# Evicting both dense tiles of a chunk from PSUM together, 512 columns at a time

### Which function is being tuned?

```python
def conv_ffn(h, w_up, conv_w, conv_b, w_down):
    u = h @ w_up                                   # 256x1024 @ 1024x5632
    up = jnp.pad(u, ((0, 0), (CONV_WIDTH - 1, 0), (0, 0)))
    c = conv_b
    for k in range(CONV_WIDTH):                    # 3 taps
        c = c + conv_w[k] * up[:, k:k + s]
    a, val = jnp.split(c, 2, axis=-1)
    return (jax.nn.gelu(a, approximate=True) * val) @ w_down

def _swiglu(h, w_gate, w_up, w_down):
    return (jax.nn.silu(h @ w_gate) * (h @ w_up)) @ w_down
```

### What does the change do?

Tiles get a place (0 to 3) that starts at an even number for each run of chunks, the eight banks become one PSUM tensor, and both tiles of a chunk are copied by one 128x512 activation and added by one 128x512 operation. The lists of ScalarE and VectorE are reordered around them. In the attention's input stage, both FFNs and most of the mixer's input stage the pair form is used; the gates, the compression and the mix tiles keep the single form.

```diff
+    def before(self, t):
+        return max((x for x in range(max(t - 6, 0), t) if self.place[x] == self.place[t]), default=-1)
...
+        def low_pair(t, scale=1.0):
+            x, y = PLAN.place[t], bank_of(t)
+            act.wait_ge(sum_ready, t + 2)
+            if t in EXTRA:
+                act.wait_ge(tile_out, PLAN.before(t + 1) + 1)
+            f(low[:, x:x + 2, :], psum[:, y:y + 2, S:2 * S], ACT.Copy, scale=scale).then_inc(low_ready, 2)
...
# ScalarE, convolutional FFN
             for j, (c, t) in enumerate(p["up"]):
                 s = j % 2
+                split_to(c + 3, 0)
+                if j:
+                    act.wait_ge(conv_ready, 44 * L + 2 * j)
+                    y = CB[:, 1 - s, 0, :]
+                    f(y, y, ACT.Gelu_apprx_tanh).then_inc(act_ready, 1)
+                split_to(c + 3)
+                low_pair(t)
                 for n in range(2):
-                    low_copy(t + n)
-                    split_to(c + 3, n)
-                    if n == 0 and j:
-                        act.wait_ge(conv_ready, 44 * L + 2 * j)
-                        y = CB[:, 1 - s, 0, :]
-                        f(y, y, ACT.Gelu_apprx_tanh).then_inc(act_ready, 1)
-                for n in range(2):
-                    act.wait_ge(tile_out, t + n + 1)
+                    act.wait_ge(tile_out, t + 2)
...
# ScalarE, the other FFNs
                 for j, (c, t) in enumerate(p["up"][k]):
-                    for n in range(2):
-                        low_copy(t + n)
+                    low_pair(t)
                     split_to(c + 3, 0)
-                    act.wait_ge(tile_out, t + 1)
+                    act.wait_ge(tile_out, t + 2)
...
+        def pair_sum(t, dst, scale=1.0):
+            x, y = PLAN.place[t], bank_of(t)
+            dve.wait_ge(low_ready, t + 2)
+            if scale == 1.0:
+                v.tensor_tensor(dst, psum[:, y:y + 2, 0:S], low[:, x:x + 2, :], ALU.add).then_inc(tile_out, 2)
...
# VectorE, convolutional FFN
             for j, (c, t) in enumerate(p["up"]):
                 if j:
                     conv(j - 1)
-                for n in range(2):
-                    if j >= 2:
-                        dve.wait_ge(conv_ready, 44 * L + 2 * j - 2)
-                    tile_sum(t + n, UB[:, j % 2, n, 2:S + 2])
-                    split_to(c + 3, n)
+                split_to(c + 3, 0)
+                if j >= 2:
+                    dve.wait_ge(conv_ready, 44 * L + 2 * j - 2)
+                pair_sum(t, UB[:, j % 2, :, 2:S + 2])
+                split_to(c + 3)
...
# TensorE
             if t >= 4:
-                pe.wait_ge(tile_out, t - 3)
+                pe.wait_ge(tile_out, PLAN.before(t) + 1)
```

More of the change, by code:

```diff
@@ L94, in __init__ @@
         self.size, self.free, self.loads = [], [], []
+        self.place, self.cursor = [], 0
         self.one = [self.first_block() for _ in range(DEPTH)]
@@ L103, in wide @@
         self.chunks, self.tiles = c + 1, t + tiles
+        for _ in range(tiles):
+            self.place.append(self.cursor % 4)
+            self.cursor += 1
         self.size.append(size)
@@ L130, in token_major, with align @@
                     last=(done(n - 1, 0), done(n - 1, 1)))
+    def align(self):
+        self.cursor += self.cursor % 2
+    def before(self, t):
+        return max((x for x in range(max(t - 6, 0), t) if self.place[x] == self.place[t]), default=-1)
     def up(self):
+        self.align()
         return [self.wide(2) for _ in range(KF)]
@@ L287, in build @@
     PC = U1[:, 15, :].rearrange("p (b h c) -> p b h c", b=2, h=8)
-    bank = [ctx.enter_context(nc.psum_tensor(f"bank{n}", [P, 512], F32)) for n in range(8)]
+    psum = ctx.enter_context(nc.psum_tensor("psum", [P, 8, 512], F32))
+    bank = [psum[:, n, :] for n in range(8)]
     def C(name):
@@ L406, in mix_order, with bank_of @@
         return [(0, 0), (1, 0), (0, 1), (1, 1)] if x == 0 else [(0, 0), (0, 1), (1, 0), (1, 1)]
+    def bank_of(t):
+        return EXTRA[t] if t in EXTRA else PLACED.get(t, PLAN.place[t])
     def tile_bank(t):
-        return bank[EXTRA[t] if t in EXTRA else PLACED.get(t, t % 4)]
+        return bank[bank_of(t)]
     def gate_place(j):
@@ L429, in z_bank @@
     def z_bank(h):
-        y = PLAN.two[0]["in"][-1][1] % 4
+        y = PLAN.place[PLAN.two[0]["in"][-1][1]]
         x = 2 - y
@@ L614, in low_copy @@
             if t in EXTRA:
-                act.wait_ge(tile_out, t - 3)
-            f(low[:, t % 4, 0:n], tile_bank(t)[:, n:2 * n], ACT.Copy, scale=scale).then_inc(low_ready, 1)
+                act.wait_ge(tile_out, PLAN.before(t) + 1)
+            f(low[:, PLAN.place[t], 0:n], tile_bank(t)[:, n:2 * n], ACT.Copy, scale=scale).then_inc(low_ready, 1)
+        def low_pair(t, scale=1.0):
[4 more added lines that the diff above has]
+            f(low[:, x:x + 2, :], psum[:, y:y + 2, S:2 * S], ACT.Copy, scale=scale).then_inc(low_ready, 2)
         def square(src, th, k):
@@ L701, in _ @@
         split_to(2, 0)
-        for t in range(2):
-            low_copy(t)
+        low_pair(0)
         split_to(2)
@@ L721, in _ @@
                     act.wait_ge(sum_ready, t + 1)
-                    f(low[0:4 * N_CMP, t % 4, 0:P], tile_bank(t)[0:4 * N_CMP, P:2 * P], ACT.Copy).then_inc(low_ready, 1)
+                    f(low[0:4 * N_CMP, PLAN.place[t], 0:P], tile_bank(t)[0:4 * N_CMP, P:2 * P], ACT.Copy).then_inc(low_ready, 1)
                 elif c == 8:
@@ L731, in _ @@
                     t = p["early"][(c - 9) // 2][1] if c > 8 else t0 + 2 * c
-                    if t:
+                    if c > 8:
                         low_copy(t)
                         low_copy(t + 1)
+                    elif t:
+                        low_pair(t)
                 if early:
@@ L918, in _ @@
                     split_to(c + 3)
[L919 to L925, removed]
+                if n < 7:
+                    low_pair(t, SCALE if n < 2 else 1.0)
+                else:
+                    logs(0)
+                    low_copy(t)
+                    logs(1)
+                    sticks(0)
+                    logs(2)
+                    low_copy(t + 1)
                 if n == 4:
@@ L962, in tile_sum @@
         def tile_sum(t, dst, n=S, scale=1.0):
-            b = t % 4
+            b = PLAN.place[t]
             dve.wait_ge(low_ready, t + 1)
@@ L969, in tile_sum @@
                 v.scalar_tensor_tensor(dst, tile_bank(t)[:, 0:n], scale, low[:, b, 0:n], ALU.mult, ALU.add).then_inc(tile_out, 1)
+        def pair_sum(t, dst, scale=1.0):
[3 more added lines that the diff above has]
+                v.tensor_tensor(dst, psum[:, y:y + 2, 0:S], low[:, x:x + 2, :], ALU.add).then_inc(tile_out, 2)
+            else:
+                v.scalar_tensor_tensor(dst, psum[:, y:y + 2, 0:S], scale, low[:, x:x + 2, :], ALU.mult, ALU.add).then_inc(tile_out, 2)
         def bias(n, th, which, factor):
@@ L1080, in _ @@
         split_to(2, 0)
-        for t in range(2):
-            tile_sum(t, U1[:, PLACE[t], :])
+        pair_sum(0, U1[:, QA:QA + 2, :])
         split_to(2)
@@ L1139, in _ @@
                     cmp_lo(c - 7)
[L1140 to L1143, removed]
+                if c < 6:
+                    if t0 + c:
+                        pair_sum(t0 + 2 * c, U1[:, PLACE[2 * c]:PLACE[2 * c] + 2, :])
+                elif c == 8:
+                    tile_sum(t0 + 12, U1[:, KW, :])
                 elif c in (9, 11):
@@ L1152, in _ @@
                     r = slice(0, 4 * N_CMP)
-                    v.tensor_tensor(HE[r, n, :], tile_bank(t)[r, 0:P], low[r, t % 4, 0:P], ALU.add).then_inc(tile_out, 1)
+                    v.tensor_tensor(HE[r, n, :], tile_bank(t)[r, 0:P], low[r, PLAN.place[t], 0:P], ALU.add).then_inc(tile_out, 1)
                     split_to(c0 + c + 3)
@@ L1357, in _ @@
                     split_to(c + 3)
[L1358 to L1368, removed]
+                if n < 7:
+                    pair_sum(t, U2[:, 2 * PANELS[n]:2 * PANELS[n] + 2, :], SCALE if n < 2 else 1.0)
+                else:
+                    clamped(0)
+                    clamped(1)
+                    tile_sum(t, U2[:, 2 * PANELS[n], :])
+                    softplus(0)
+                    clamped(2)
+                    clamped(3)
+                    softplus(1)
+                    softplus(2)
+                    tile_sum(t + 1, U2[:, 2 * PANELS[n] + 1, :])
             for h in range(3, 8):
@@ L1597, in enter @@
                         if dh == 0 and t + m >= 4 and t + m not in EXTRA:
-                            pe.wait_ge(tile_out, t + m - 3)
+                            pe.wait_ge(tile_out, PLAN.before(t + m) + 1)
                         out_ = tile_bank(t + m)[:, :].rearrange("p (x t) -> p x t", x=2)[:, :, 0:P]
```

### What does the profiler show before the change?

How to read it: one execution, slowest core, us unless ns; L and a number is a source line. 1 busy time by engine, 2 the same in 40 slices (tenths; PEclk the granted TensorE clock), 3 DMA queues, 4 the chain that set the end, 5 groups by cost and what they waited for, 6 DMA issues and landing times.

```text
span 1697.7 us, 26081 instructions
## 1 busy us (share of the span) xinstructions
PE 1681.8 (99%) x9714; PEld 1441.0 (85%) x9714; DVE 1217.0 (72%) x1832; ACT 1030.9 (61%) x1933; POOL 694.6 (41%) x672
## 2 busy tenths in 40 slices
PE   8999999999999999999999999999999999999998
PEld 7868888889868988889888978888898888788887
DVE  7977799958868799957664757665576647576663
ACT  5687666645786766655553657554565536575543
POOL 4154166602046176506660052673066600517640
PEclk9999999999999999999999999999999999999999
DMA  8925486576807676649656636866496665357662
GB/s 242 240 72 159 135 234 192 174 223 174 208 20 207 162 204 185 214 146 248 188 185 223 202 96 155 227 177 217 142 244 182 190 227 190 108 143 218 186 211 75
DMA packets 416352, 306.70 MB, mean 181 GB/s; under 512 B 10179, under 2 KB 369013, under 8 KB 416226
## 3 DMA queue, kind: packets, MB, share of 16 engines
q1 hardware_dynamic: 415536, 304.51, 61.7%
q0 software_dynamic: 688, 0.53, 0.1%
q10 hardware_dynamic: 2, 0.00, 0.0%
HBM read 303.95 MB, written 1.05 MB: 180 GB/s over the span
## 4 chain that ended last, share of the span: by engine, by line
PE 92%; DVE 4%; ACT 1%; DMA 1%; POOL 1%; issue 1%; SPq 0%; DVEq 0%; POOLq 0%
PE bank L1537 33%; PE bank L1540 16%; PE bank L1651 9%; PE bank L1652 9%; PE bank L1653 9%; PE bank L1603 3%; PE bank L1614 3%; PE bank L1611 3%; DVE whl L959 1%; DMA raw<-in_w_in 1%; PE bank L1584 1%; PE bank L1855 1%; PE bank L1825 1%; DVE PB L1215 1%; PE bank L1573 1%; PE bank L1575 1%
## 5 line engine op out<-in xcount | busy, mean ns | idle before, releaser
L959 DVE TENSOR_TENSOR whl<-raw,whl 128x1024 fp32r<-128x1024 f32 (+2 forms) x572 | 738.8, 1315 | 171.7 <-ACT whl L593 167.1
L1537 PE MATMUL bank<-hsA,whl 128*128 128x512 f32 x2384 | 762.9, 397 | 0.7 <-DVE U L969 0.6
L593 ACT ACTIVATE whl<-raw 128x1024 fp32r<-128x1024 f32 (+2 forms) x572 | 575.4, 1029 | 161.6 <-PE bank L1653 103.9
L1540 PEld LDWEIGHTS bank<-hsA,whl 128*128 128x128 f32 x2384 | 447.9, 188 | 101.4
L1540 PE MATMUL bank<-hsA,whl 128*128 128x256 f32 x2384 | 473.0, 278 | 0.0
L1537 PEld LDWEIGHTS bank<-hsA,whl 128*128 128x128 f32 x2384 | 369.3, 189 | 6.0 <-issue 3.2
L593 ACT ACTIVATE low<-bank 128x256 f32<-128x256 f32 x390 | 145.6, 379 | 274.9 <-PE bank L1537 255.3
L1402 POOL TENSOR_TENSOR HB<-CB,UB 128x256 f32<-128x256 f32 x88 | 123.7, 1405 | 337.9 <-ACT CB L596 337.2
L1651 PE MATMUL bank<-whl,hid 128*128 128x512 f32 x528 | 205.9, 390 | 0.0
L1653 PE MATMUL bank<-whl,hid 128*128 128x512 f32 x528 | 205.4, 389 | 0.0
L1652 PE MATMUL bank<-whl,hid 128*128 128x512 f32 x528 | 205.4, 389 | 0.0
(11 more groups left out here) (227 smaller groups left out, 2033.1 us busy)
## 6 DMA issues: line engine op xcount, KB each, us to landing
raw<-in_ffn_w_up SPq DMA_DIRECT2D x176, 512.0 KB, 5.3
raw<-in_ffn_w_down SPq DMA_DIRECT2D x120, 512.0 KB, 4.6
raw<-in_w_in SPq DMA_DIRECT2D x96, 512.0 KB, 6.3
raw<-in_ffn_w_gate SPq DMA_DIRECT2D x88, 512.0 KB, 4.1
raw<-in_w_out SPq DMA_DIRECT2D x32, 512.0 KB, 4.7
raw<-in_ffn_w_down SPq DMA_DIRECT2D x24, 256.0 KB, 3.0
G<-in_norm_g SPq DMA_DIRECT2D x12, 512.0 KB, 8.1
raw<-in_cmp_w SPq DMA_DIRECT2D x8, 512.0 KB, 5.9
```

The costliest lines, as they stand in the source:

```text
L593: return nc.scalar.activation(out_, in_, func, **kw)
L959: v.tensor_tensor(wlo[c_ % RING][:, x:y], raw[:, c_ % RAW, x:y], whi[c_ % RING][:, x:y].bitcast(F32), ALU.subtract)\
L1537: return mm(out_[:, 0:2 * n], whi[slot][:, at:at + P], rhs[:, 0:2 * n], start=x == 0, stop=False, **g32)
L1540: return mm(out_[:, n:2 * n], wlo[slot][:, at:at + P], rhs[:, 0:n], start=False, stop=False, **g32)
```

### What were the times without the change?

| what | value |
|---|---|
| median of 3 runs | 1699.01 us (1698.98 to 1699.31) |
| span of the profiled execution | 1697.7 us |
| PE (TensorE matmul) busy | 1681.8 us, 99% |
| DVE (VectorE) busy | 1217.0 us, 72% |
| ACT (ScalarE) busy | 1030.9 us, 61% |
| POOL (GpSimd) busy | 694.6 us, 41% |
| copies to `low`, 128x256, x390 | 145.6 us, 379 ns each |
| additions to `UB`, 128x256, x264 | 108.8 us, 416 ns each |
| chain of waits: PE / DVE / ACT | 92% / 4% / 1% |

### What did the forecast say?

VectorE was taken to set the pace in the convolutional FFN, its round growing from 5.70 to 6.55 us. 0.85 us over about 42 rounds is 36 us, taken as 30 us: 1728 us, range 1716 to 1739 us.

### What happened to the run time?

New time over old: 1.0067, so slower.

| | before | changed |
|---|---|---|
| median | 1699.01 us (1698.53 to 1699.31) | 1710.53 us (1709.69 to 1710.99) |
| ratio | | 1.0067 (1.0057 to 1.0078) |
| span of the profiled execution | 1697.7 us | 1708.8 us |
| DVE busy | 1217.0 us | 1174.1 us |
| ACT busy | 1030.9 us | 1018.1 us |

What follows compares the result with a forecast made beforehand.

Steps and rivals of the forecast that it cites:

- Where the change acts: Whole kernel: VectorE sets the pace only in the convolutional FFN, 44 chunks; all other stages give back at most 1 us.
- The closed loop: Convolutional FFN: hand-over, Gelu, split, copy, hand-over, 1.96 us, then addition, second subtraction and taps; 6.55 us a chunk against 5.70.
- The taps' 2.63 us: Convolutional FFN, VectorE: the four tap operations enter the new loop at 2.63 us.
- The second subtraction: Convolutional FFN, VectorE: enters the new loop at 1.35 us, or 1.2 us if it meets less interference.
- The sum: Convolutional FFN: 1.96, 0.61, 1.35 and 2.63 make 6.55 us a chunk against 5.70; 0.85 us over about 42 rounds, 36 us.
- The lower case: Convolutional FFN: the second subtraction meets less interference and lasts 1.2 us, so the loss is nearer 28 us than 36 us.
- The direction: Whole kernel: slower by over 0.2% with chance 0.91, within 0.2% 0.04, faster by over 0.2% 0.05.
- TensorE's lead: Each stage's end: the lead of TensorE absorbs some microseconds of the loss.

### Why the direction was right and the size wrong

Main cause: in the convolutional FFN's list, ScalarE copies both tiles only after the Gelu, which needs VectorE's taps, and after the second half of the weight split. VectorE then waits 0.88 us in every round for the copy. The loop that this closes (taps, Gelu, half a split, copy of both tiles, addition, subtraction, taps) is 5.91 us long. The round was 5.71 us, and TensorE alone needs 5.57 us. With the copy moved ahead of that half of the split, pairs kept, the kernel took 1697.9 us instead of 1710.53; with the convolutional FFN alone put back to single tiles and the old order, 1699.18 us. Both bring back the time of before.

- *Where the change acts.* The prediction said that only the convolutional FFN can lose or gain, since VectorE sets the pace there and TensorE elsewhere, with no more than 1 us in all other stages. The runs agree: with that FFN put back the ratio to the kernel before is 1.0001 (0.9992 to 1.001), an interval of about 1.5 us to either side.
- *The closed loop.* It named the chain taps, Gelu, split, pair copy, pair addition, second subtraction, taps, with 1.96 us from the end of the taps to the addition. The loop is there, and this part measured 2.02 us (231.94 to 233.96), as the hand-over from copy to addition is 0.13 us and not 0.03.
- *The taps' 2.63 us.* This is the step that failed: the prediction put the four taps into the new loop at the 2.63 us that they took in the old order. That was not the taps' own time; in the new order they take 1.66 us. GpSimd's three operations start when the Gelu is done. In the old order VectorE has no idle time, and GpSimd's second and third operations ran into the taps: each made one tap take 0.96 us instead of 0.48. With one operation of GpSimd left out of the kernel before, the taps took 2.15 us in the rounds where one operation still met them and 1.66 us in those where none did. In the new order VectorE's idle time and its addition from PSUM let GpSimd catch up, and its third operation meets the second subtraction instead. The kernel before shows the 1.67 us too, in the first round of each convolutional FFN.
- *The second subtraction.* Put at 1.35 us, start to start; it measured 1.62 us (228.66 to 230.28), because that third operation now runs beside it. With one operation of GpSimd left out of the changed kernel its record fell from 1.70 to 1.22 us and the loop to 5.43 us.
- *The sum.* Predicted 6.55 us a round; with the measured terms it is 2.02 + 0.61 + 1.62 + 1.66 = 5.91 us. Instead of 0.85 us a round over the old one it is 0.20, 8.8 us over 44 rounds. (The lower case, with a subtraction of 1.2 us, comes to 29 us by the prediction's own terms, and not to 28.)
- *The direction.* It came out right in part by luck. With the taps at 1.66 us and the other terms as predicted the loop is 5.58 us, less than the old 5.71, and there would have been next to no loss to forecast. The taps, put 0.97 us too long, covered the subtraction, put 0.27 us too short, and the late banks.
- *TensorE's lead.* The prediction took some microseconds off for it. The sign was wrong. In the two convolutional FFNs TensorE's weight loads waited 2.3 us in 14 places before, from 283.8 us on in the first of them, and 14.2 us in 35 places after, from 217.0 us on. That is 11.9 us more, of which the longer rounds are 8.8: before, TensorE ran ahead of VectorE for most of a stage, and now both banks come free late and it is held at once. Single tiles in the new order support it: their round is only 0.02 us longer than the old one, and the kernel took 1703.64 us, 4.5 us more than with the old order. That the lost lead is what makes up the other 3 us is read from these waits; no run changed the number of banks.

On the two engines beside each other, the Trainium skill, SBUF — State Buffer, section "Who interferes with whom", says that a VectorE instruction with two SBUF inputs contends with a GpSimd instruction that reads SBUF, that the sharing is an exclusive lock, and that the order of issue decides which of the two is blocked. A VectorE instruction with at most one SBUF input, outside the two-port modes, does not contend, it says. The traces agree: taps and subtractions (both inputs in SBUF) were stretched, by 0.97 and 0.49 us, while the additions from PSUM stayed at 0.69 us and GpSimd's operation beside VectorE's idle time and the addition at 0.74 us. The wait was most of the other's rest and not quite all of it: the subtraction that started at 234.57 met an operation of GpSimd with 0.62 us to run and took 0.49 us longer.

The Trainium skill, Perfetto Trace Analysis, section "Optimizing Scalar/DVE Operations", says that larger operations can help an engine that is saturated, and that breaking instructions up may let work be done sooner where an engine that is not saturated causes bubbles on others. The second shows here: in the new order single tiles were 6.9 us faster than pairs. A gain by the first does not: even with the copy moved forward, where VectorE's round fell from 5.71 to 5.59 us, the ratio to the kernel before was 0.9994 (0.9984 to 1.0003).

### What carries over to other kernels?

Before two evictions are merged, write down each engine's list with the waits and look for a loop through them: here the merged copy stood behind the Gelu, the Gelu waits for VectorE's taps, and VectorE waits for the copy. One moved line was worth 12.6 us. Durations from a trace hold for the neighbours that they ran beside; if the change shifts VectorE against GpSimd, take the duration from a place where GpSimd is idle (1.67 us for the taps in the first round of the kernel before, 1.22 us for the subtraction), and count for each operation of GpSimd that may fall on it what such a meeting cost elsewhere (0.48 us for a tap). And ask whether the engine that sets the pace has a lead that a late release takes away.

### What did the runs show of the hardware?

GpSimd's 128x256 multiplication into the float32r tile took 0.74 us while VectorE idled or added from PSUM, and 1.72 us while VectorE worked on two SBUF inputs without a break. VectorE's four taps took 1.66, 2.15 or 2.63 us with none, one or two of GpSimd's operations on them, and the 1024-column subtraction 1.21 to 1.70 us. This time lies inside the record of the operation that is held up, and no idle time shows ahead of it. An idle time of VectorE can thus be paid back in part by shorter operations: 0.88 us of idle time made the round only 0.20 us longer. A 128x512 addition from PSUM took 0.69 us for two of 0.41, and a pair of 256-column ones back to back 0.76 us, so that pairing saves 0.07 us of VectorE's time, and not the 0.13 that the records' difference gives.
